# Early conversions, an early gain, early slope tables and a plain fp32 neighbour block in a hybrid decoder layer

## The chip, the cores and the metric

One Trainium2 chip, all 8 of its cores. The time is the device time of the slowest core, in microseconds (us). The matrix engine is TensorE (PE in the profile), then VectorE (DVE), ScalarE (ACT), GpSimd (POOL) and SyncE (SP), which issues most of the DMAs. Everything is float32 in memory.

## What is computed

One layer of a decoder on 1024 prompt positions and 8 single decode positions, model width 1024. Cut to what matters here:

```python
def rmsnorm(x, g):
    y = x * lax.rsqrt(jnp.mean(x * x, axis=-1, keepdims=True) + EPS)
    return y * g

def merge_and_ffn(x, a, b, ga, gb, w_oa, w_ob, w_out, ln2_g, w_up, w_down):
    h = jax.nn.sigmoid(ga) * (a @ w_oa) + jax.nn.sigmoid(gb) * (b @ w_ob)
    x = x + h @ w_out
    xn = rmsnorm(x, ln2_g)
    return x + jnp.square(jax.nn.relu(xn @ w_up)) @ w_down

u, v, q, k, va, ga, gb = split(rmsnorm(x, ln1_g) @ w_in)
a = gelu(u) * (tril(sgu_w) @ rmsnorm(gelu(v), sgu_norm_g) + sgu_b)     # chunks of 128 positions, 8 groups
b = attention(q, k, va)     # 16 heads, 4 kv heads, window 128, a sink per head, bias -slope(h) * distance
y = rmsnorm(merge_and_ffn(x, a, b, ga, gb, ...), lnf_g)
```

## The kernel before, in words

**Tiling.** Each core owns 128 prompt positions and one decode position (a tile of 130 columns with a pad). It streams all weights from memory once, in 132 chunks of 512 KB; a chunk is 512 rows by 256 columns of a weight matrix. Two chunks (down: eight) make a pair of 128-column output tiles, and the pairs are numbered p through the stages v (pairs 0 to 3), kv (4, 5), q (6 to 9), u, ga, gb, oa, ob, out, up and down. Chunks 0 to 7 are v, 8 to 11 are kv.

**Precision.** TensorE gets each weight as a high part (`w_hi`, fp32r) and a rest (`w_lo`, fp16). ScalarE makes the high part of a chunk from the raw one (`high`, recorded at line 357 as every copy of ScalarE is), VectorE makes the rest (`rest`, line 547). A few high parts are made by VectorE (line 545). The activations are split the same way (`x_cat` holds high and low part side by side, `x_16` a 16-bit copy). Per chunk TensorE runs eight matmuls with `w_hi` (line 1197) and eight with `w_lo` (line 1204).

**Order of the work.** Every engine has its own program, written out over the chunks c. There are 8 slots of raw weights and 8 of converted ones. `split_by(c)` (line 86) says up to which chunk the conversions are made by the time of chunk c: before, two ahead at first and up to seven ahead from chunk 15 on. In each engine's loop, iteration c does, in this order, what the next pair's start asks for (`early`, `first_half`), taking out a finished pair (`take_out` on ScalarE, `add` on VectorE, line 605), the conversions up to `split_by(c)`, and then the rest (`second_half`). Engines run their programs strictly in order. SP loads chunk c into slot c mod 8 when `lo_ready` says that the rest of chunk c - 8 is made (line 317).

**The opening.** SP issues the first half of x, chunk 0, the second half, chunk 1, chunk 2, the neighbour's x (`xp`), chunks 3 to 5, the column `mask_col` and the sinks (`nsink`, lines 328 and 329), and the next chunks. ACT issues the gains (line 368). ScalarE squares x (line 378), TensorE sums the squares (line 1000), VectorE makes the variance (lines 569, 570), GpSimd takes it to the power -1/2 (`rsqrt`, line 821), TensorE spreads it over the partitions (lines 1007, 1008), VectorE multiplies x with gain and spread (eight operations, line 585), ScalarE copies the high part, VectorE makes the low one (line 590) and the 16-bit copy (line 556). Then chunk 0 can start.

**The neighbour block.** Attention needs K and V of the 128 positions before the core's own. `keys_values_before` (in `between`, ahead of pairs 4 and 5, chunks 8 and 10) computes them from the neighbour's x, split in three forms (`xp_hi`, `xp_lo`, `xp_16`), with 24 matmuls a pair (lines 1020, 1021, 1024). The squares of the neighbour's x are made and folded on GpSimd (lines 825, 804), and TensorE sums two tiles of them ahead of pair 2 (line 1032).

**The norm of v.** Ahead of pair 8 (chunk 16) TensorE sums its squares (line 1000), VectorE makes the variance at its iteration 16, GpSimd the power, and ahead of pair 9 (chunk 18) TensorE spreads it (line 1007).

**The bias tables.** `distances` makes `dist` from `mask_col` on GpSimd ahead of pair 2 (lines 831 to 841), and `slope_biases(g)` multiplies it with the slopes of four heads into `alibi` (line 845): table 0 in stage kv, tables 1 to 3 two pairs ahead of the scores of their group. VectorE adds them to the scores (`mask`, lines 614 and 616). GpSimd also normalises the probabilities (line 852), adds the mixing's bias (line 932) and makes the decode bias (line 937).

## Time and profile before

| | |
|---|---|
| median of 2 runs | 304.71 us (304.69 to 304.73) |
| the profiled execution's own time | 304.37 us |
| its span (slowest core) | 302.7 us |
| spans of all cores | 299.6 to 302.7 us |
| mean granted TensorE clock, by core | 0.944 to 0.951 |
| busy: PE, DVE, ACT, POOL | 253.7 (84%), 251.1 (83%), 193.6 (64%), 128.8 (43%) us |
| DMA | 73.07 MB, mean 241 GB/s |
| chain that ended last | PE 36%, DVE 19%, ACT 16%, issue 13%, POOL 12%, DMA 2% |

The span runs from the first to the last instruction of a core; the execution's own time holds 1.7 us around it. Busy shares are means over stages with different limits, so a part of the change is judged by the rows of the stage where it lies. The line of an instruction can be that of a helper: all copies of ScalarE have line 357.

### The profile page before, as it was taken

The page shows a single profiled execution, that of the slowest core. Times are in us where ns is not written, and L with a number is a line of the kernel's source. Part 1 is how long each engine was busy: PE and PEld are TensorE (multiplying, and loading weights), DVE is VectorE, ACT ScalarE, POOL GpSimd, SP SyncE. Part 2 cuts the span into 40 slices and gives each one's busy share as a digit, 9 for nine tenths or more (in the row PEclk, how much of TensorE's full clock was granted, in tenths as well). Part 3 has the DMA queues.
Part 4 walks back from the last instruction along what each step waited for, and adds up shares of the span by engine and source line. Part 5 has one row for each costly group of instructions (what it writes and reads, how often), then busy time and mean ns, then how long its engine had stood idle before and what let it go on. Part 6 is the DMA issues. An engine that isn't in the chain of part 4 may idle for free.

```text
span 302.7 us, 6246 instructions; the slowest of 8 cores (299.6 to 302.7 us)
## 1 busy us (share of the span) xinstructions
PE 253.7 (84%) x2418; PEld 235.3 (78%) x2418; DVE 251.1 (83%) x346; ACT 193.6 (64%) x309; POOL 128.8 (43%) x123
## 2 busy tenths in 40 slices
PE   2457999789979769799997793999988898899972
PEld 2356999779968658689896693999977798799972
DVE  0477899987599999998887866697999999999842
ACT  3328658846948777786945774568666663966720
POOL 1340569051090831333358186204666667316041
PEclk9999799959989998999999798699999999999996
DMA  7985799999846746789898686688999999799801
GB/s 184 305 306 182 212 302 324 289 225 333 271 156 166 233 152 228 193 263 280 263 298 262 201 271 204 191 261 241 279 256 293 272 283 289 206 296 336 282 0 70
DMA packets 21197, 73.07 MB, mean 241 GB/s; under 512 B 3024, under 2 KB 3152, under 8 KB 21168
## 3 DMA queue, kind: packets, MB, share of 16 engines
q1 hardware_dynamic: 21024, 72.66, 78.9%
q8 instruction: 19, 0.31, 0.4%
q14 instruction: 10, 0.08, 0.1%
q10 hardware_dynamic: 144, 0.02, 0.0%
HBM read 71.86 MB, written 1.06 MB: 241 GB/s over the span
## 4 chain that ended last, share of the span: by engine, by line
PE 36%; DVE 19%; ACT 16%; issue 13%; POOL 12%; DMA 2%; DVEq 0%; POOLq 0%; SPq 0%; ACTq 0%
PE ps L1197 20%; ACT w_hi L357 11%; PE ps L1204 9%; DVE w_lo L547 9%; POOL relu L857 2%; DMA x<-x_own 2%; DVE relu L629 2%; PE ps L1000 2%; ACT low_sums L357 1%; POOL prob L852 1%; POOL tmp L902 1%; PE ps L993 1%; POOL h_a L946 1%; POOL x L907 1%; POOL tmp L911 1%
## 5 line engine op out<-in xcount | busy, mean ns | idle before, releaser
L547 DVE SCALAR_TENSOR_TENSOR w_lo<-raw,w_hi 128x1024 f16<-128x1024 f32 x132 | 180.4, 1383 | 24.6 <-ACT w_hi L357 24.3
L357 ACT ACTIVATE w_hi<-raw 128x1024 fp32r<-128x1024 f32 x129 | 132.5, 1050 | 6.3 <-DMA raw<-weights 6.2
L1197 PE MATMUL ps<-x_cat,w_hi 128*128 128x260 f32 x608 | 100.5, 312 | 13.9 <-DVE x_cat L590 3.9
L1197 PEld LDWEIGHTS ps<-x_cat,w_hi 128*128 128x128 f32 x608 | 85.5, 207 | 17.6 <-issue 6.4
L1204 PE MATMUL ps<-x,w_lo 128*128 128x130 f16 x608 | 51.5, 230 | 0.6 <-DVE w_lo L547 0.5
L357 ACT ACTIVATE low_sums<-ps 128x260 f32<-128x260 f32 x54 | 20.5, 379 | 39.4 <-PE ps L1204 39.3
L1204 PEld LDWEIGHTS ps<-x,w_lo 128*128 128x128 f16 x608 | 37.7, 103 | 4.9 <-DVE w_lo L547 1.0
L1197 PE MATMUL ps<-r_cat,w_hi 128*128 128x260 f32 x256 | 38.6, 293 | 0.6 <-DVE tmp L605 0.6
L1197 PEld LDWEIGHTS ps<-r_cat,w_hi 128*128 128x128 f32 x256 | 32.7, 189 | 0.8 <-DVE tmp L605 0.7
L852 POOL TENSOR_TENSOR prob<-prob,rden 128x1024 f32<-128x1024 f32 x4 | 11.0, 2750 | 41.0 <-DVE rden L643 41.0
L861 POOL TENSOR_TENSOR r_cat<-relu,r_cat 128x260 fp32r<-128x260 f32 x16 | 24.9, 1557 | 0.0
L857 POOL TENSOR_TENSOR relu<-relu 128x260 f32<-128x260 f32 x16 | 10.0, 627 | 31.4 <-DVE relu L629 31.4
L1204 PE MATMUL ps<-r,w_lo 128*128 128x130 f16 x256 | 20.2, 221 | 2.1 <-DVE w_lo L547 1.4
L357 ACT ACTIVATE r_cat<-relu 128x260 fp32r<-128x260 f32 x16 | 6.7, 422 | 19.2 <-POOL relu L857 19.2
L1204 PEld LDWEIGHTS ps<-r,w_lo 128*128 128x128 f16 x256 | 14.7, 97 | 4.1 <-DVE w_lo L547 2.7
L1197 PE MATMUL ps<-h_cat,w_hi 128*128 128x260 f32 x64 | 11.2, 318 | 4.3 <-POOL h_cat L968 3.4
L821 POOL TENSOR_TENSOR rstd<-var,mhalf 128x2 f32<-128x2 f32 x4 | 4.7, 1164 | 24.0 <-DVE var L570 24.0
L1197 PEld LDWEIGHTS ps<-h_cat,w_hi 128*128 128x128 f32 x64 | 9.4, 212 | 4.9 <-issue 2.8
L401 ACT ACTIVATE prob<-prob,nmax 128x257 f32<-128x257 f32 x16 | 7.9, 499 | 8.1 <-DVE nmax L616 8.1
L915 POOL TENSOR_TENSOR y<-y,x 128x260 f32<-128x260 f32 x3 | 4.1, 1365 | 20.7 <-DVE y L605 20.7
L946 POOL TENSOR_TENSOR h_a<-h_a,ga 128x260 f32<-128x260 f32 x4 | 5.8, 1458 | 11.7 <-DVE h_a L603 11.7
L1204 PE MATMUL ps<-a,w_lo 128*128 128x130 f16 x128 | 10.7, 229 | 0.0
(179 smaller groups left out, 334.7 us busy)
## 6 DMA issues: line engine op xcount, KB each, us to landing
raw<-weights SPq DMA_DIRECT2D x132, 512.0 KB, 6.0
x<-x_own SPq DMA_DIRECT2D x2, 260.0 KB, 4.7
y_out<-y SPq DMA_DIRECT2D x2, 260.0 KB, 2.4
xp<-x_prev SPq DMA_DIRECT2D x1, 512.0 KB, 11.2
mix_w<-sgu_t SPq DMA_DIRECT2D x1, 512.0 KB, 8.6
mix_b<-sgu_b SPq DMA_DIRECT2D x1, 512.0 KB, 8.7
kv_out<-kv SPq DMA_DIRECT2D x1, 260.0 KB, 4.9
kt_dec<-cache_kt SPq DMA_DIRECT2D x1, 128.0 KB, 9.6
```

The costliest lines, as they stand in the source:

```text
L357: return nc.scalar.activation(dst, src, ACT.Copy, scale=scale)
L401: last = nc.scalar.activation(s_, s_, ACT.Exp, scale=-1.0, bias=nmax[:, g % 2, h:h + 1], accum_out=den[:, g % 2, h:h + 1])
L547: stt(out=w_lo[:, c % RING], in0=raw[:, c % RAW], scalar=W_SCALE, in1=w_hi[:, c % RING].bitcast(F32), op0=ALU.mult, op1=ALU.subtract).then ...
L629: stt(out=relu[:, n % RELU], in0=tmp[:, (FIRST["up"] + n) % TMP], scalar=0.0, in1=rstd_b[:, :].unsqueeze(1).to_broadcast([P, 2, TT]), op0= ...
L821: nc.gpsimd.tensor_tensor(rstd[:, n, 0:2], var[:, n, 0:2], mhalf[:, 0:2], ALU.pow).then_inc(rstd_ready, 1)
L852: two(p_, p_, rden[:, g % 2, :].unsqueeze(2).to_broadcast([P, HPG, 2 * P]), ALU.mult).then_inc(probs_ready, 1)
L857: two(relu[:, n % RELU], relu[:, n % RELU], relu[:, n % RELU], ALU.mult).then_inc(r_sq_ready, 1)
L861: two(r_cat[:, 2 * n:2 * n + 2, 1, :], relu[:, n % RELU], r_cat[:, 2 * n:2 * n + 2, 0, :].bitcast(F32), ALU.subtract).then_inc(r_split, 1)
L946: two(h_a[:, tiles(p), :], h_a[:, tiles(p), :], ga[:, tiles(p), :], ALU.mult).then_inc(h_a_ready, 1)
L1000: last = mm(ps[0:rows, bank + col % 2, col:col + 1], src[:, k, :], ones[:, :], start=(k == 0), stop=(k == stop))
L1197: mm(ps[:, slot(p) + j, 0:2 * TT], w_hi[:, c % RING, i, j * P:(j + 1) * P], x_[:, k, :, :].rearrange("p a t -> p (a t)"), start=(k == 0), ...
L1204: last = mm(ps[:, slot(p) + j, 0:TT], w_lo[:, c % RING, i, j * P:(j + 1) * P], x16[:, k, :], start=False, stop=(end and i == KH - 1))
```

## The change

- `split_by(c)` is c + 1 + 7 from the start. Seven chunks are converted in the opening and the eighth in iteration 0.
- SP issues both halves of x first and then the chunks. `mask_col` and the sinks are issued by ACT, around the gains.
- VectorE multiplies x with the gain as soon as both are there (two operations of 4 tiles), ahead of the rest of chunk 0, and with the spread afterwards (two operations).
- GpSimd makes the distances and tables 0 and 1 ahead of `rsqrt(0)`, and tables 2 and 3 right behind it. Its squares of the neighbour's x are gone; ScalarE makes them, and TensorE sums all eight tiles.
- The neighbour block is eight plain fp32 matmuls a pair, of the neighbour's x times the unscaled gain (`xp_g`, made by ScalarE in the opening) with the raw weights. A raw slot of stage kv is loaded anew only when these matmuls are done.

The diff, without the declarations of tiles and semaphores:

```diff
 def split_by(c):
-    return min(NCHUNK, c + 1 + min(AHEAD, 2 + max(c, 0) // 3))
+    return min(NCHUNK, c + 1 + AHEAD)
...
                 if c >= RAW:
                     sp.wait_ge(lo_ready, c - RAW + 1)
+                    if STAGE_OF[CHUNKS[c - RAW][0]] == "kv":
+                        sp.wait_ge(kv_before, CHUNKS[c - RAW][0] - FIRST["kv"] + 1)
                 sp.dma_start(raw[:, c % RAW], weights[c]).then_inc(w_in[c % RAW], 16)
...
                 sp.dma_start(x[:, ks, :], x_own[:, ks, :]).then_inc(x_in[half], 16)
-                load(half)
-            for c in range(2, NCHUNK):
+            for c in range(NCHUNK):
                 load(c)
...
-                if c == 5:
-                    sp.dma_start(mask_col[:, :], prev_mask.to_broadcast([P, 1])).then_inc(small_in, 16)
-                    sp.dma_start(nsink[:, :], sinks.to_broadcast([P, H])).then_inc(small_in, 16)
...
+            act.dma_start(mask_col[:, :], prev_mask.to_broadcast([P, 1])).then_inc(small_in, 16)
             act.dma_start(gain[:, :, :], gains).then_inc(gain_in, 16)
+            act.dma_start(nsink[:, :], sinks.to_broadcast([P, H])).then_inc(small_in, 16)
...
-            for c in range(2):
+            for c in range(3):
                 high(c)
             for half in range(2):
                 ks = slice(half * KH, (half + 1) * KH)
-                act.wait_ge(x_g_ready, KH * (half + 1))
+                act.wait_ge(x_g_ready, half + 1)
                 copy(x_cat[:, ks, 0, :], x_g[:, ks, :]).then_inc(x_hi, 1)
-            for c in range(2, split_by(-1)):
+            for c in range(3, 5):
                 high(c)
+            act.wait_ge(xp_in, 16)
+            nc.scalar.activation(xp_sq[:, :, :], xp[:, :, :], ACT.Square).then_inc(xp_squared, 1)
+            for c in range(5, split_by(-1)):
+                high(c)
+            for k in range(KT):
+                last = copy(xp_g[:, k, :], xp[:, k, :], gain[:, G1, k:k + 1])
+            last.then_inc(xp_gained, 1)
...
-                if c == 2:
-                    act.wait_ge(xp_in, 16)
-                    for k in range(KT):
-                        copy(xp_hi[:, k, :], xp[:, k, :], gain_s[:, G1, k:k + 1]).then_inc(xp_high, 1)
...
+            dve.wait_ge(gain_ready, 1)
+            for half in range(2):
+                ks = slice(half * KH, (half + 1) * KH)
+                dve.wait_ge(x_in[half], 16)
+                tt(x_g[:, ks, :], x[:, ks, :], gain_s[:, G1, ks].unsqueeze(2).to_broadcast([P, KH, TT]), ALU.mult).then_inc(x_gained, 1)
             rest(0)
             variance(0, B_STAT)
             rest(1)
-            dve.wait_ge(gain_ready, 1)
             dve.wait_ge(spread_done, 1)
-            for k in range(KT):
-                stt(out=x_g[:, k, :], in0=x[:, k, :], scalar=gain_s[:, G1, k:k + 1], in1=spread_of(B_STAT),
-                    op0=ALU.mult, op1=ALU.mult).then_inc(x_g_ready, 1)
+            for half in range(2):
+                ks = slice(half * KH, (half + 1) * KH)
+                dve.wait_ge(x_gained, half + 1)
+                tt(x_g[:, ks, :], x_g[:, ks, :], spread_of(B_STAT).unsqueeze(1).to_broadcast([P, KH, TT]), ALU.mult).then_inc(x_g_ready, 1)
...
-                if c == 2:
-                    split_before()
...
-            rsqrt(0)
-            pool.wait_ge(xp_in, 16)
-            chain.link(two(xp_sq[:, :, :], xp[:, :, :], xp[:, :, :], ALU.mult))
-            chain.link(fold(xp_sq, 4))
-            fold(xp_sq, 2).then_inc(sq_ready[0], 1)
...
+            distances()
+            slope_biases(0)
+            slope_biases(1)
+            rsqrt(0)
+            slope_biases(2)
+            slope_biases(3)
...
-                    distances()
...
-                if p == FIRST["kv"]:
-                    slope_biases(0)
-                if p + 2 in SCORES[1:]:
-                    slope_biases(SCORES.index(p + 2))
...
-                pe.wait_ge(xp_split, KT)
-                pe.wait_ge(xp_16_ready, 1)
+                pe.wait_ge(xp_gained, 1)
                 out = ps[:, B_KV, j * CW:(j + 1) * CW]
                 for half in range(2):
                     c = c0 + half
-                    pe.wait_ge(lo_ready, c + 1)
+                    pe.wait_ge(w_in[c % RAW], 16 * (c // RAW + 1))
                     for i in range(KH):
                         k = half * KH + i
-                        mm(out, xp_hi[:, k, :], w_hi[:, c % RING, i, :], start=(k == 0), stop=False)
-                        mm(out, xp_lo[:, k, :], w_hi[:, c % RING, i, :], start=False, stop=False)
-                    for i in range(KH):
-                        k = half * KH + i
-                        last = mm(out, xp_16[:, k, :], w_lo[:, c % RING, i, :], start=False, stop=(k == KT - 1))
+                        last = mm(out, xp_g[:, k, :], raw[:, c % RAW, i, :], start=(k == 0), stop=(k == KT - 1))
...
-                    pe.wait_ge(sq_ready[0], 1)
-                    pe.wait_ge(x_g_ready, KT)
-                    for k in range(2):
-                        last = mm(ps[:, B_STAT, 2:3], xp_sq[:, k, :], ones[:, :], start=(k == 0), stop=(k == 1))
+                    pe.wait_ge(xp_squared, 1)
+                    pe.wait_ge(x_g_ready, 2)
+                    for k in range(KT):
+                        last = mm(ps[:, B_STAT, 2:3], xp_sq[:, k, :], ones[:, :], start=(k == 0), stop=(k == KT - 1))
```

## Rows read from the trace of the kernel before

**Rows 1.** Table of stretches: busy us of each engine, granted clock, DMA share, GB/s

```profile
core 3: us, PE busy (x) PEld busy (x) DVE busy (x) ACT busy (x) POOL busy (x), PEclk, DMA share, GB/s
34.40:41.10 6.70, 6.70 (x69) 6.38 (x68) 5.59 (x6) 5.07 (x7) 6.14 (x8) 1.00 0.97 277
46.00:55.00 9.00, 9.00 (x102) 8.70 (x100) 9.00 (x7) 6.74 (x12) 6.74 (x4) 1.00 0.99 316
63.00:82.00 19.00, 19.00 (x168) 17.80 (x170) 12.83 (x21) 12.30 (x26) 3.74 (x3) 0.87 0.90 277
82.00:125.00 43.00, 33.75 (x301) 29.35 (x299) 42.68 (x70) 30.20 (x55) 21.45 (x8) 0.92 0.63 191
```

**Rows 2.** Timeline, 0 to 30 us, all engines: start, us, what, [idle before]

```profile
0.79 0.40 ACTq L368 DMA_DIRECT2D gain<-gains  x1
...
6.05 0.78 SPq L328 DMA_DIRECT2D mask_col<-prev_mask  x1
...
8.24 0.64 ACT L378 ACTIVATE x_sq<-x 128x520 f32<-128x520 f32 x1 [3.37 <-DMA x<-x_own]
...
8.93 2.14 PE L1000 MATMUL ps<-ones,x_sq 128*128 128x1 f32 x16 [1.81 <-ACT x_sq L378]
...
11.40 1.61 POOL L821 TENSOR_TENSOR rstd<-var,mhalf 128x2 f32<-128x2 f32 x1 [9.15 <-DVE var L570]
...
14.51 2.17 DVE L585 SCALAR_TENSOR_TENSOR x_g<-x,gain_s,ps 128x130 f32<-128x130 f32 x8 [2.06 <-PE ps L1008]
...
16.59 1.53 DVE L590 TENSOR_TENSOR x_cat<-x_g,x_cat 128x520 fp32r<-128x520 f32 x1
...
18.27 2.07 PE L1197 MATMUL ps<-x_cat,w_hi 128*128 128x260 f32 x8 [3.90 <-DVE x_cat L590]
```

**Rows 3.** Timeline, 23 to 55 us, TensorE

```profile
23.64 1.20 PE L1197 MATMUL ps<-x_cat,w_hi 128*128 128x260 f32 x8
...
36.88 0.36 PE L1020 MATMUL ps<-w_hi,xp_hi 128*128 128x256 f32 x1
...
45.43 1.20 PE L1197 MATMUL ps<-x_cat,w_hi 128*128 128x260 f32 x8
...
46.92 1.21 PE L1197 MATMUL ps<-x_cat,w_hi 128*128 128x260 f32 x8
...
54.38 0.72 PE L1000 MATMUL ps<-ones,sq 128*128 128x1 f32 x8
```

**Rows 4.** Timeline, 58 to 66 us, VectorE and TensorE

```profile
60.97 0.14 DVE L569 TENSOR_SCALAR var<-ps 2x1 f32<-2x1 f32 x1
...
63.27 2.10 PE L1197 MATMUL ps<-x_cat,w_hi 128*128 128x260 f32 x8
```

**Rows 5.** The page's DMA issues: size, us from issue to landing

```profile
gain<-gains ACTq DMA_DIRECT2D x1, 16.0 KB, 3.2
...
nsink<-sinks SPq DMA_DIRECT2D x1, 8.0 KB, 14.8
```

**Rows 6.** Timeline, 88 to 108 us, GpSimd and VectorE

```profile
88.20 3.57 DVE L547 SCALAR_TENSOR_TENSOR w_lo<-raw,w_hi 128x1024 f16<-128x1024 f32 x1
...
88.80 1.88 POOL L845 TENSOR_TENSOR alibi<-dist,slopes 128x1024 f32<-128x1024 f32 x1
...
103.98 4.97 POOL L845 TENSOR_TENSOR alibi<-dist,slopes 128x1024 f32<-128x1024 f32 x1
...
107.11 1.86 DVE L614 COPY prob<-nsink 128x4 f32<-128x4 f32 x1
```

**Rows 7.** The converted weights' tile, whole span: ns min/median/max, first and last start

```profile
L547 DVE SCALAR_TENSOR_TENSOR w_lo<-raw,w_hi x132: 1182/1225/3573, 9.9 to 288.7; 128x1024 f16<-128x1024 f32 x132
L357 ACT ACTIVATE w_hi<-raw x129: 1039/1049/1109, 8.8 to 287.5; 128x1024 fp32r<-128x1024 f32 x129
```

**Rows 8.** Line 1060, the mixing's matmuls: ns min/median/max, first and last start

```profile
L1060 PE MATMUL ps<-mix_w,vn x16: 275/275/327, 73.5 to 75.2; 128*128 128x128 f32 x16
```

**Rows 9.** The raw weights' DMAs issued by SP, 0 to 40 us (19 of them)

```profile
DMA to landing us min/median/max: 3.8/7.5/16.1
```

**Rows 10.** Line 614, the copy of four sink columns: ns min/median/max, starts

```profile
L614 DVE COPY prob<-nsink x4: 156/1007/1862, 71.2 to 122.2; 128x4 f32<-128x4 f32 x4
```

More of the change, by code:

```diff
@@ L147, in build_step @@
         x2_cat = place("x2_cat", [P, KT, 2, TT], F32R, at_cat)
-        xp_hi = place("xp_hi", [P, KT, P], F32R, r_prev)
-        xp_lo = place("xp_lo", [P, KT, P], F32R, r_prev + 4 * KT * P)
+        xp_g = place("xp_g", [P, KT, P], F32, r_prev)
         a_cat = place("a_cat", [P, KT, 2, TT], F32R, r_prev)
@@ L175, in build_step @@
         ga, gb = place("ga", [P, KT, TT], F32, r_ga), place("gb", [P, KT, TT], F32, r_gb)
-        xp_16 = place("xp_16", [P, KT, P], F16, r_gb)
         x2, y = place("x2", [P, KT, TT], F32, r_ga), place("y", [P, KT, TT], F32, r_gb)
@@ L556, in to_16 @@
                 return ts(dst, hi.bitcast(F32), F16_MAX, -F16_MAX, ALU.min, ALU.max)
-            def split_before():
-                for k in range(KT):
-                    dve.wait_ge(xp_high, k + 1)
-                    stt(out=xp_lo[:, k, :], in0=xp[:, k, :], scalar=gain_s[:, G1, k:k + 1], in1=xp_hi[:, k, :].bitcast(F32),
-                        op0=ALU.mult, op1=ALU.subtract).then_inc(xp_split, 1)
-                to_16(xp_16[:, :, :], xp_hi[:, :, :]).then_inc(xp_16_ready, 1)
             def variance(n, bank):
```

7 lines of the change are left out of this document (3 added, 4 removed).

## The prediction

> **What bounds the kernel now.** I read the table of stretches first, then the timeline of the opening, then TensorE's line up to 63 us, then VectorE beside GpSimd from 82 to 125 us.
>
> The table of stretches [rows 1] shows that the bound changes with the stage. From 46 to 55 us TensorE and VectorE are both busy all the time and DMA moves 316 GB/s at a share of 0.99. From 63 to 82 us TensorE has no gap (19.00 of 19 us). From 82 to 125 us VectorE is busy 42.68 of 43 us while TensorE has 33.75: there VectorE sets the pace. The change touches three places, so I price those.
>
> The opening [rows 2]: the gain's DMA is the first that ACT issues, at 0.79; the second half of the squares of x waits 3.37 us for its transfer and runs at 8.24, TensorE's second half of the sums runs 8.93 to 11.07, GpSimd's power starts at 11.40, the scaling of x (eight operations, 2.17 us) at 14.51 after the spread, and TensorE starts chunk 0 at 18.27. From the end of the spread (I take 14.43, just ahead of the scaling) to chunk 0 is 3.84 us.
>
> TensorE afterwards [rows 3]: chunk 2 starts at 23.64, the first block of the neighbour's matmuls at 36.88, chunk 10 at 45.43. One chunk without a gap is 46.92 - 45.43 = 1.49 us, so the six chunks 2 to 7 would take 8.94 us and took 13.24: 4.3 us were waits for conversions and the four records of the neighbour's squares.
>
> The wait ahead of chunk 18 [rows 4]: the variance of v runs on VectorE at 60.97, and chunk 18 starts at 63.27, 2.30 us later. That variance stands in VectorE's order behind the rest of chunk 22.
>
> **The change, part by part**, against the profiled execution (span 302.7 us, its own time 304.37 us; the median of the two runs is 304.71, 0.3 more).
>
> *1. ACT's three DMAs and the order of SP.* On ACT the mask takes the gain's place at 0.79; SP took 0.78 us to issue it and ACT 0.40 for the gain [rows 2]. So the gain goes out at 1.6 instead of 0.8 and the sinks at 2.0, ending (at the mask's price) at 2.8; the table load behind them moves too, and is over by 4.1. With the gain's 3.2 us to landing [rows 5] it is there at 4.8 (before: 4.0); with 0.25 for gain_s and 0.64 for each square [rows 2] the squares end at 5.7 and 6.35. The second half of x is no longer behind 512 KB of weights, so the 3.37 us wait goes; the most that is won there is that wait. TensorE's two sums then run back to back, 5.8 to 10.1 (2.14 each), against 11.07 before: 1.0 us earlier. What is late next is GpSimd.
>
> *2. GpSimd ahead of the power.* Before the power stand now the distances and two slope tables. The six operations of the distances lay between 34.4 and 41.1 us, 6.14 us busy with the first piece of table 0 among it, in the old place beside VectorE's conversions [rows 1]. With an idle VectorE I take 1.2 us for the three ahead of the wait for mask and sinks (hidden by that wait) and 1.0 us for the three behind it, since none of them is longer than a quarter of a table; the ends are 0.5 and 4. The sinks land, at the gain's 3.2 us plus issue, at 5.8; the other end is the 14.8 us that they took behind six weight chunks [rows 5], that is 16.8. Two tables at 1.88 [rows 6] end at 5.8 + 1.0 + 3.8 = 10.6. VectorE wants the rest of chunk 0 (1.22 us, [rows 7]) from 8.6 on, behind which stands the variance. The two engines hold each other up where both read SBUF: x_cat's low part took 1.53 us at 16.59 [rows 2] beside GpSimd, though at the rate of the median conversion (1.225 us for 1024 elements) its 520 elements are 0.62. With one such turn each, the power starts at 11.8 and ends at 13.7 at the latest, with the rest of chunk 1 ahead of it; before it ended at 13.01. I take 13.7: 0.7 us later. The ends are 12.5 and 17.
>
> The spread costs the same 1.4 us (13.01 to 14.43), so it ends at 15.1. Then two operations of 0.62 each stand for eight, with ScalarE's copy (0.64) beside the second, and the low part at 0.65: chunk 0 could start 2.2 us behind the spread, not 3.84. But tables 2 and 3 now stand on GpSimd directly behind the power, 13.7 to 17.5, and the low part wants to run at 16.4: it comes at 17.5 and chunk 0 at 18.3. That is what it was (18.27). The 1.0 us that the tables take here is the other end below it: 17.3.
>
> The row of x_cat's low part shows that the loser waits. The Trainium skill, page "SBUF — State Buffer", section "SBUF: two separate sides", says more: the port pair is locked for a whole instruction, by GpSimd or by a VectorE instruction with two SBUF inputs, and the other is blocked until it ends. By that rule the low part gets nothing before table 3 ends, chunk 0 at 18.3; if the two merely shared the port it would be about 17.5. The row of x_cat's low part, 1.53 for 0.62, does not tell the two apart.
>
> *3. Seven slots converted ahead.* ScalarE's 1.05 and VectorE's 1.225 us per chunk [rows 7] do not change in number, they move. Behind the split of x VectorE needs about 1.5 us more for x and then 5 x 1.22 = 6.1 for chunks 2 to 6, so from 18.2 to 26, while TensorE reaches chunk 2 at 23.7 and chunk 4 at 28. Chunks 2 to 7 then run at 1.49 each: 8.94 us. Eight squares' sums on TensorE instead of two: the 8 records at 54.38 took 0.72 [rows 3], so 16 take 1.4 (ends 1.1 and 2.14, what the 16 of the opening took). The squares themselves go from GpSimd to ScalarE (about 1.05, as a chunk's copy; ScalarE is free from 17 us until chunk 1 is done at 23.7), the eight copies of the neighbour's x stay on ScalarE; VectorE loses its eight low parts and a conversion.
>
> *4. The neighbour's block in plain fp32.* Before, two blocks and two chunks lay between 36.88 and 45.43: (8.55 - 2 x 1.49) / 2 = 2.79 us a block of 24 matmuls [rows 3]. After, there are eight with 256 columns. The nearest row is the mixing [rows 8]: 16 records of 128 columns for eight plain fp32 matmuls, 0.11 us a record (73.5 to 75.2). Twice the columns make 8 x 2 x 0.22 = 3.5 us a block; the ends are 2.8 (it costs what it did) and 4.4 (the 275 ns of a record). Added: 0.7 a block.
>
> So chunk 10 starts at 18.3 + 5.37 (chunks 0 and 1, 18.27 to 23.64 before) + 8.94 + 1.4 + 3.5 + 2.98 (chunks 8, 9) + 3.5 = 44.0. Before: 45.43. That is 1.4 us.
>
> *5. The new wait on SP.* Loads 16 and 17 wait for the first block of the neighbour's matmuls (37.5), 18 and 19 for the second (44.0), and behind them in SP's queue stand mix_w and all later chunks. Before, SP waited for conversions alone. ScalarE's copy of chunk 22 needs five more transfers behind 18 (mix_w, 19 to 22). On an empty queue a chunk took 3.8 us to land, the least of the first 19 [rows 9]; at 297 GB/s (mean of 316 and 277, [rows 1]) 512 KB take 1.77. Chunk 22 lands at 44.0 + 3.8 + 5 x 1.77 = 56.7, is converted by 59.0, the variance follows, and chunk 18 starts 2.3 us later: 61.3. Before 63.27: 2.0 us are won. The cover of this wait is thin. What was VectorE's backlog becomes a DMA wait, and each us of later landing of chunk 22 is a us of the stage; at 277 GB/s for all five it is 0.6 us more, at 316 0.6 less.
>
> *6. Tables out of the VectorE stage.* Table 2 ran on GpSimd at 88.80 and the conversion at 88.20 took 3.57 us beside it and the operation ahead of it [rows 6]. Without the table the conversion gets the port at 88.8, ends at 90.0 and not at 91.7: 1.7 us. Table 3 (103.98, 4.97 us with its waits) stood against a copy of four columns at 107.11 that took 1.86 us; the shortest of the four such copies took 0.16 [rows 10], so 1.7 us. VectorE has no gap here [rows 1], so both go to the span: 3.4 us. Below, this is 0 if GpSimd's other operations meet VectorE in their place. Table 1 ran in the stretch where TensorE is the bound and is worth nothing. Behind 125 us nothing is changed, and I let the later stages move as a whole.
>
> **Sum.** 304.37 - 2.0 - 3.4 = 299.0; on the median's footing, 0.3 more: 299.3 us.
>
> **The rivals.**
>
> *B, the opening gives more.* GpSimd finishes the tables ahead of the rest of chunk 0 and loses no turn, so the power starts at 10.3 and chunk 0 at about 15.8 instead of 18.3. Everything up to chunk 18 is then 2.5 us earlier: 296.8. For it: the sums are ready 1.0 us earlier. Against it: 0.3 us lie between the tables' end and the sums' in my count, and both distances and tables are priced without any VectorE beside them.
>
> *C, only the opening counts.* VectorE's stage gives its 3.4 us back, because normalising the probabilities (also GpSimd, 1.9 us) or another table-sized operation meets it elsewhere, or the five transfers run at 277 GB/s and the stage of TensorE at 63 to 82 us starves: 302.7.
>
> *D, the sinks land late; slower.* The mechanism is one wait: GpSimd's third distance operation waits for mask and sinks, and the power of the norm is behind it. If the sinks' 128 small packets land only behind the weights, as before (14.8 us to landing), it is at 16.8; distances and tables 21.6, power 22.4, spread 23.8, chunk 0 at 27.0 instead of 18.3. That is 8.7 us, less the 2.0 and 3.4 that are won: 3.3 slower than before, 308.0. Up to a landing at 8.1 nothing is lost (8.1 + 1.0 + 3.8 + 0.8 is my 13.7), from there us for us, and from 13.5 the kernel is slower than before. For it: the row of the sinks. Against it: they go by ACT's own queue, and the gain landed in 3.2 us there with x under way on SP's.
> By the Trainium skill, page "DMA: Bandwidth & Descriptors", section "Queues, rings and completion order", each DMA engine goes round its queues packet by packet. By that rule the sinks wait for a packet of the weights each and not for six chunks, and D does not happen; the gain's 3.2 us agree.
>
> **How the numbers follow.** Forecast 0.52, B 0.20, C 0.19, D 0.09. What this measurement can tell from no change is 2%, 6.1 us: faster by more is below 298.6. The forecast stands 0.7 above that line, so a bit over a third of its chance lies below (0.18), and with B 0.38 is faster. Slower by over 2% is above 310.8: D with a still later landing, 0.03. Within 2%: 0.59. The range reaches from B with the cheaper ends of 3 and 4 (296.3) to C with the dearer ends and a start one turn of GpSimd later (304.8).
>
> **What would show it.** Right: chunk 0 at 17 to 19 us; no gap on TensorE from chunk 2 to the first neighbour block; that block 3.4 to 3.6 us; SP waiting for it ahead of load 16; chunk 10 near 44, chunk 18 near 61; a VectorE stage from there to 125 that is about 3.4 us shorter. Wrong: the power behind 14.5 us; a landing of the sinks beyond 8; neighbour blocks above 4 us; ScalarE waiting for weights over 1 us a time between 50 and 80 us; conversions of over 3 us still in the VectorE stage.

## The result and the profile after

| | before | after |
|---|---|---|
| median | 304.63 us (10 runs) | 309.25 us (11 runs, 306.72 to 309.93) |
| the profiled execution | 304.37 us | 309.37 us |
| spans of the cores | 299.6 to 302.7 us | 298.0 to 307.6 us |

The ratio is 1.0141, with a 95% interval of 1.0115 to 1.0166: 1.4% slower, where 1.8% faster was forecast. In some executions the cores of one die run at a lower granted clock: the ratio here and below leaves such disturbed executions out and so is what counts, a median can hold them, and of e7 to e10 the table of chunks below takes the six cores whose clock was not lowered.

The first view of the profile after is that of the cores:

```profile
core 0: 307.3 us, clock 0.954
core 1: 301.3 us, clock 0.952
core 2: 299.1 us, clock 0.961
core 3: 307.6 us, clock 0.957
core 4: 298.0 us, clock 0.963
core 5: 305.2 us, clock 0.963
core 6: 305.5 us, clock 0.959
core 7: 298.0 us, clock 0.960
```

The cores lie 9.6 us apart, before 3.1, and the clock does not explain it: it is 0.957 on the slowest core and 0.963 and 0.960 on the two fastest. The mean of the eight spans rose by only 1.2 us (301.5 to 302.7), that of the slowest by 4.9. Of cores 0 and 1, 2 and 3, 4 and 5, 6 and 7, one is at 298 to 301 and the other at 305 to 308. Three cores are faster than the fastest core before; the time is that of the slowest.

The opening of core 3 (timeline, all engines) answers to [rows 2]:

```profile
0.79 0.41 ACTq L365 DMA_DIRECT2D mask_col<-prev_mask  x1
1.23 0.45 ACTq L366 DMA_DIRECT2D gain<-gains  x1
1.71 0.45 ACTq L367 DMA_DIRECT2D nsink<-sinks  x1
...
8.13 0.23 ACT L354 ACTIVATE gain_s<-gain 128x32 f32<-128x32 f32 x1 [4.44 <-DMA gain<-gains]
8.39 1.17 ACT L377 ACTIVATE x_sq<-x 128x520 f32<-128x520 f32 x2
...
9.17 4.17 PE L993 MATMUL ps<-ones,x_sq 128*128 128x1 f32 x32 [9.17 <-ACT x_sq L377]
...
11.62 1.66 POOL L830 TENSOR_SCALAR dist<-dist,mask_col 128x128 f32<-128x128 f32 x1 [7.97 <-DMA nsink<-sinks]
...
17.62 1.69 POOL L818 TENSOR_TENSOR rstd<-var,mhalf 128x2 f32<-128x2 f32 x1
...
23.73 2.07 PE L1185 MATMUL ps<-x_cat,w_hi 128*128 128x260 f32 x8 [3.06 <-ACT w_hi L354]
```

The gain is there only at 8.1, so the squares wait for it although x has come. GpSimd goes on with the sinks at 11.6. The power starts at 17.6, not 11.4, though the variance that it reads was made at 13.6, and chunk 0 starts at 23.73, not 18.27.

TensorE afterwards (timeline) answers to [rows 3, 4]. Chunk 2, the first neighbour block, chunks 8, 10 and 18 start here:

```profile
29.05 1.21 PE L1185 MATMUL ps<-x_cat,w_hi 128*128 128x260 f32 x8
...
39.80 3.67 PE L1012 MATMUL ps<-raw,xp_g 128*128 128x256 f32 x16
...
43.12 1.30 PE L1185 MATMUL ps<-x_cat,w_hi 128*128 128x260 f32 x8
...
49.55 1.30 PE L1185 MATMUL ps<-x_cat,w_hi 128*128 128x260 f32 x8
...
70.49 2.10 PE L1185 MATMUL ps<-x_cat,w_hi 128*128 128x260 f32 x8
```

From chunk 10 to chunk 18 it is 20.9 us, before 17.8. Why, two views of core 3 tell: what SP waited for between 20 and 75 us (in total, times, longest), and the chain of waits (start us, us, what):

```profile
SPq L317 <- PE ps L1012: 16.0, 2, 11.1
...
39.96 3.52 PE ps L1012 x16
...
43.50 0.02 SPq L317
...
43.56 4.44 DMA raw<-weights
...
51.20 1.24 DVE w_lo L549
52.43 0.46 SPq L318
...
53.43 12.74 DMA raw<-weights
...
66.19 1.06 ACT w_hi L354
...
67.35 1.23 DVE w_lo L549
...
68.78 0.71 POOL rstd L818
...
70.56 2.03 PE ps L1185 x8
```

SP stood 16.0 us in two waits for the neighbour's matmuls, 11.1 us of it for the first block. By the chain the first block of matmuls releases SP, SP the load of chunk 16, its landing the copies and rests of the next chunks, and they SP again; the 12.74 us of the last transfer release chunk 22's copy, its rest, the variance of v and chunk 18. The second block (46.23 to 49.9) holds SP too, until 49.97, but is not on this chain. Chunk 15 had landed at 40.0, so from there until chunk 16 was issued at 43.56 no weights were under way. Before, a backlog of VectorE stood ahead of chunk 18: with the conversions alone made earlier (e10 below) chunks 10 to 18 take 14.1 us instead of 18.1. Chunk 22 lands at 66.2.

Two stretches of core 3 and of core 4, in the table of stretches:

```profile
core 3: us, PE busy (x) PEld busy (x) DVE busy (x) ACT busy (x) POOL busy (x), PEclk, DMA share, GB/s
40.00:50.00 10.00, 10.00 (x67) 9.07 (x67) 5.24 (x10) 4.63 (x7) 0.31 (x1) 1.00 0.35 107
50.00:60.00 10.00, 10.00 (x110) 9.46 (x108) 4.01 (x6) 3.55 (x7) 5.37 (x4) 1.00 0.71 220
...
core 4: us, PE busy (x) PEld busy (x) DVE busy (x) ACT busy (x) POOL busy (x), PEclk, DMA share, GB/s
40.00:50.00 10.00, 10.00 (x91) 9.39 (x91) 3.33 (x5) 3.73 (x7) 5.66 (x4) 1.00 0.50 192
50.00:60.00 10.00, 8.84 (x95) 8.33 (x95) 7.52 (x10) 7.99 (x16) 0.87 (x2) 1.00 1.04 361
```

From 40 to 50 us DMA moves 107 GB/s on core 3 and 192 on core 4, where core 3 had 316 from 46 to 55 us before, and core 4 is back earlier. All eight cores together moved 1160 GB/s in that stretch, before 2474; from 50 to 60 us it was 2346, before 2408, and from 60 to 70 us 2327, before 2385. So nothing was caught up by then.

The DMA view shows how two neighbours take turns (GB/s in 40 slices of 0.9 us from 30 us on; core 4 first, then core 5):

```profile
GB/s 410 401 350 155 5 0 0 0 0 18 0 228 387 405 155 0 0 0 0 73 378 405 414 419 410 428 428 410 378 314 314 255 282 237 223 282 296 396 351 362
...
GB/s 428 396 350 273 373 419 419 382 132 9 0 0 0 0 0 18 55 332 310 309 141 18 9 0 36 123 396 246 250 350 346 364 218 232 269 323 287 323 287 332
```

Core 4 goes on at 48 us (slice 21) and gets 378 to 428 GB/s until 56.1; for most of that time core 5 has nothing to load (up to 52.5, the end of slice 25). Core 5 then starts with core 4 at work, gets 396 once and then 218 to 364. Who comes first has the pair's share of the memory to itself, who comes later does not. So 3.4 us between core 4 and core 3 at chunk 0 (20.28 and 23.73) are 4.3 at chunk 10 (45.22 and 49.55) and 9.9 at chunk 18 (60.61 and 70.49).

The mean start of chunks over the cores, from TensorE's timeline of each, is the common yardstick of all that follows (us; "to" is the time from one chunk's start to the other's):

```
kernel                  chunk 0  2 to 8  8 to 10  10 to 18  chunk 18 (min to max)  28 to 44
before                   17.8     15.4     5.8      18.1    62.1 (60.8 to 63.3)     44.5
after                    22.4     14.1     6.4      17.8    65.7 (60.6 to 70.6)     42.2
e1 power first           25.3     14.1     6.4      18.9    69.6 (64.8 to 72.4)     42.2
e2 tables late           15.8     17.6     6.4      19.0    63.7 (61.0 to 66.8)     44.5
e3 split, no wait        21.5     14.7     5.8      13.9    60.9 (59.3 to 64.0)     42.5
e4 blocks early          21.7     17.6     3.0      16.2    63.2 (61.5 to 66.2)     42.5
e5 before + fp32         17.6     14.4     6.4      19.4    62.8 (59.7 to 65.0)     44.9
e6 conv. + gain          16.0     17.5     5.8      14.3    58.6 (56.9 to 61.0)     44.9
e7 before, tables        17.5     15.4     5.8      18.0    61.7 (58.9 to 62.7)     43.1
e8 conv. + gain, tables  15.1     18.2     5.8      14.2    58.2 (57.0 to 61.0)     42.5
e9 split + wait          22.0     15.0     5.8      19.1    66.7 (62.7 to 70.9)     42.1
e10 conversions only     17.9     15.8     5.8      14.1    58.7 (57.5 to 60.6)     44.6
e11 gain only            17.7     15.3     5.8      18.2    61.9 (60.5 to 63.0)     44.7
e12 e8, blocks early     16.7     20.7     3.0      16.2    61.5 (59.4 to 62.5)     42.6
```

The cores also part in it. At chunk 0 the first and the last core lie 1.9 us apart before and 4.2 after, at chunk 18 they lie 2.4 and 10.0 apart. e3, without SP's wait, keeps 4.7 at 4.7; e9, with it, goes from 4.1 to 8.2.

### The profile page after: what moved, and what is told of

Read it like the earlier page. It is cut to its first block, busy times and chain, and to the rows that moved or that the text cites. A ratio compares the mean times of both kernels' runs of the same rounds, so it can differ in the third digit from the quotient of the medians.

```text
span 307.6 us, 6228 instructions; the slowest of 8 cores (298.0 to 307.6 us)
## 1 busy us (share of the span) xinstructions
PE 253.4 (82%) x2414; PEld 234.7 (76%) x2414; DVE 243.1 (79%) x333; ACT 195.6 (64%) x310; POOL 117.0 (38%) x120
## 4 chain that ended last, share of the span: by engine, by line
PE 32%; DVE 16%; ACT 14%; POOL 14%; issue 13%; DMA 9%; ACTq 0%; DVEq 0%; SPq 0%; POOLq 0%
PE ps L1185 17%; ACT w_hi L354 10%; DVE w_lo L549 8%; PE ps L1192 8%; DMA raw<-weights 6%; DMA nsink<-sinks 3%; POOL relu L855 2%; DVE relu L628 2%; POOL x L904 2%; PE ps L986 1%; POOL prob L843 1%; POOL tmp L899 1%; ACT low_sums L354 1%; POOL alibi L836 1%; PE ps L1012 1%
## 5 line engine op out<-in xcount | busy, mean ns | idle before, releaser
L549 DVE SCALAR_TENSOR_TENSOR w_lo<-raw,w_hi 128x1024 f16<-128x1024 f32 x132 | 177.5, 1359 | 29.2 <-ACT w_hi L354 28.4
L354 ACT ACTIVATE w_hi<-raw 128x1024 fp32r<-128x1024 f32 x129 | 133.0, 1051 | 18.7 <-DMA raw<-weights 18.7
L1185 PE MATMUL ps<-x_cat,w_hi 128*128 128x260 f32 x608 | 98.3, 307 | 11.5 <-ACT w_hi L354 3.1
L1185 PEld LDWEIGHTS ps<-x_cat,w_hi 128*128 128x128 f32 x608 | 83.4, 202 | 15.4 <-DVE tmp L604 4.1
L1192 PE MATMUL ps<-x,w_lo 128*128 128x130 f16 x608 | 50.5, 227 | 0.0
L1192 PEld LDWEIGHTS ps<-x,w_lo 128*128 128x128 f16 x608 | 36.8, 101 | 3.9
L855 POOL TENSOR_TENSOR relu<-relu 128x260 f32<-128x260 f32 x16 | 11.1, 697 | 30.4 <-DVE relu L628 30.4
L354 ACT ACTIVATE r_cat<-relu 128x260 fp32r<-128x260 f32 x16 | 6.8, 423 | 19.1 <-POOL relu L855 19.1
L1185 PE MATMUL ps<-h_cat,w_hi 128*128 128x260 f32 x64 | 11.1, 315 | 4.3 <-POOL h_cat L961 3.4
L1000 PE MATMUL ps<-ident,rstd 128*128 128x128 f32 x8 | 2.5, 410 | 11.9 <-POOL rstd L818 11.9
L993 PE MATMUL ps<-ones,x_sq 128*128 128x1 f32 (+1 forms) x32 | 4.2, 258 | 9.2 <-ACT x_sq L377 9.2
## 6 DMA issues: line engine op xcount, KB each, us to landing
mix_b<-sgu_b SPq DMA_DIRECT2D x1, 512.0 KB, 13.9
```

Of the source, the lines that this page charges most:

```text
L354: return nc.scalar.activation(dst, src, ACT.Copy, scale=scale)
L549: stt(out=w_lo[:, c % RING], in0=raw[:, c % RAW], scalar=W_SCALE, in1=w_hi[:, c % RING].bitcast(F32), op0=ALU.mult, op1=ALU.subtract).then ...
L855: two(relu[:, n % RELU], relu[:, n % RELU], relu[:, n % RELU], ALU.mult).then_inc(r_sq_ready, 1)
L1185: mm(ps[:, slot(p) + j, 0:2 * TT], w_hi[:, c % RING, i, j * P:(j + 1) * P], x_[:, k, :, :].rearrange("p a t -> p (a t)"), start=(k == 0), ...
L1192: last = mm(ps[:, slot(p) + j, 0:TT], w_lo[:, c % RING, i, j * P:(j + 1) * P], x16[:, k, :], start=False, stop=(end and i == KH - 1))
```

## The experiments

**Is it the opening?** Two orders of GpSimd. e1, on the kernel after:

```diff
+            rsqrt(0)
             distances()
             slope_biases(0)
             slope_biases(1)
-            rsqrt(0)
             slope_biases(2)
```

> The changed kernel with one edit: GpSimd takes the first power ahead of distances and tables, not behind them. Theory O (the loss sits in the opening: the power waits for the sinks' landing at 11.6 us, the distances and two tables): the power starts at about 13.5 us on every core, where the variance is ready, and not at 15.1 to 18.9; chunk 0 starts at 18.5 to 20 us and not at 20.2 to 24.4; the median falls by 3 to 4 us, to about 305. Theory W (the loss sits in SP's new wait, and the opening only moves where the engines wait): chunk 0 is earlier by 3 to 4 us but chunk 18 is not, and the median stays within 1 us of the changed kernel's 309.

Measured 311.45 us, ratio 1.0221 (1.0196 to 1.0246). The power did run at 13.14 on core 3, as soon as the variance was there, and chunk 0 still came later: 25.3 on the mean, where 18.5 to 20 was expected. Timeline of e1, VectorE, GpSimd and TensorE:

```profile
13.14 1.61 POOL L818 TENSOR_TENSOR rstd<-var,mhalf 128x2 f32<-128x2 f32 x1 [10.89 <-DVE var L564]
...
17.52 7.43 POOL L836 TENSOR_TENSOR alibi<-dist,slopes 128x1024 f32<-128x1024 f32 x4
17.55 7.96 DVE L589 TENSOR_TENSOR x_cat<-x_g,x_cat 128x520 fp32r<-128x520 f32 x1
...
25.66 2.07 PE L1185 MATMUL ps<-x_cat,w_hi 128*128 128x260 f32 x8 [9.54 <-DVE x_cat L589]
```

The four tables run without a gap, 7.43 us, and the low part of x, some 0.65 us of work, ends only when the last is over.

e2, on the kernel after: distances, tables and the DMAs of mask and sinks at their places of before.

```diff
-            distances()
-            slope_biases(0)
-            slope_biases(1)
             rsqrt(0)
-            slope_biases(2)
-            slope_biases(3)
...
-            act.dma_start(mask_col[:, :], prev_mask.to_broadcast([P, 1])).then_inc(small_in, 16)
-            act.dma_start(nsink[:, :], sinks.to_broadcast([P, H])).then_inc(small_in, 16)
```

> The changed kernel with distances, tables and the two small DMAs (mask, sinks) where they were before. Theory O: as with the power first, chunk 0 at 18 to 20 us, and the gain, which is the first on ACT again, lands within 4 us of its issue (6.9 in the changed kernel), so chunk 0 is another 1 to 3 us earlier than with the power first alone. The VectorE stage (chunk 28 to chunk 44) is longer than in the changed kernel by what the tables are worth there: 3.4 us by the prediction, 2.0 us by the difference of the two traces (44.3 before, 42.3 after on core 3). Median by theory O 304 to 306. If the tables cost the opening more than they give later, it is faster than the changed kernel; if not, slower.

Measured 309.73, ratio 1.0137 (1.0099 to 1.0174), as after. Chunk 0 is 6.6 us earlier (15.8) and 3.5 of it are gone by chunk 8: 2 to 8 takes 17.6 instead of 14.1, with ScalarE waiting 1.4 to 3.6 us a core for weights to land from chunk 0 to chunk 8, and none of it after. Another 1.2 go at chunks 10 to 18 (19.0), so that 1.9 us are left at chunk 18, and the tables at their old place cost 2.3. So the late opening may be worth up to 1.9 us of the loss, but not the loss itself: with chunk 0 two us earlier than in the kernel before, chunk 18 is still 1.6 later than there (63.7 against 62.1), and the last core's 3.5 (66.8 against 63.3). No run has the early opening, the tables' gain and SP's wait together, so its exact share is open.

**Is it the neighbour block?** e3, on the kernel after: the block in its three split forms, and with it no wait on SP.

```diff
-                    if STAGE_OF[CHUNKS[c - RAW][0]] == "kv":
-                        sp.wait_ge(kv_before, CHUNKS[c - RAW][0] - FIRST["kv"] + 1)
...
-                        last = mm(out, xp_g[:, k, :], raw[:, c % RAW, i, :], start=(k == 0), stop=(k == KT - 1))
+                        mm(out, xp_hi[:, k, :], w_hi[:, c % RING, i, :], start=(k == 0), stop=False)
+                        mm(out, xp_lo[:, k, :], w_hi[:, c % RING, i, :], start=False, stop=False)
...
+                        last = mm(out, xp_16[:, k, :], w_lo[:, c % RING, i, :], start=False, stop=(k == KT - 1))
```

> The changed kernel with the neighbour block in the split form of before (24 matmuls a pair, VectorE makes the low parts), and so without SP's wait for it. Theory W: loads 16 to 19 no longer wait for TensorE; chunk 18 starts 15.5 us behind chunk 10 on all cores and not 20.3 to 20.9 on the late ones, chunk 10 itself comes 1.3 us earlier (3.4 instead of 2.8 us a block, twice), and the median falls by 4 to 6 us, to 303 to 305. Theory O: only the 1.3 us, 307.5 to 308.

Measured 303.91, ratio 0.9965 (0.9941 to 0.999): the whole loss is gone, though chunk 0 is still at 21.5. Chunks 10 to 18 take 13.9, and chunk 18 starts at 60.9.

e4, on the kernel after: both fp32 blocks ahead of pair 3, so that SP's wait ends earlier.

```diff
-                if STAGE_OF[p] == "kv":
-                    keys_values_before(LAST_CHUNK[p] - 1, p - FIRST["kv"])
+                if p == FIRST["kv"] - 1:
+                    for j in range(2):
+                        keys_values_before(LAST_CHUNK[FIRST["kv"] + j] - 1, j)
```

> The changed kernel with both neighbour blocks ahead of pair 3 (chunk 6), still in plain fp32: the same work, but the four raw slots are given back about 7 us earlier for chunks 18 and 19, and about as before for 16 and 17. Theory W: DMA has no gap before load 18, chunk 18 starts 15.5 to 17 us behind chunk 10 on all cores, and the median falls by 3 to 4 us to 305 to 306. Theory O: within 1 us of the changed kernel.

Measured 304.49, ratio 0.999 (0.9962 to 1.0017). The same matmuls and the same wait, met earlier: the loss is gone too. SP issued the load of chunk 18 at 41.4 us on the mean of the cores, in the kernel after at 48.3.

e5, the fp32 block and its wait alone, on the kernel before:

```diff
                     sp.wait_ge(lo_ready, c - RAW + 1)
+                    if STAGE_OF[CHUNKS[c - RAW][0]] == "kv":
+                        sp.wait_ge(kv_before, CHUNKS[c - RAW][0] - FIRST["kv"] + 1)
```

> The kernel before with one part alone: the neighbour block in plain fp32 from the raw weights, with SP's wait for it. Conversions, gain and tables as before. Theory W (SP's wait is what costs): load 18 goes out behind the second block at about 46 to 47 us and not at 39.2, DMA has a gap of some us between 35 and 47, chunk 22 lands near 59 and not 54.9, chunk 18 starts at 64 to 67 us and not at 63.3; the median rises by 1 to 4 us. Rival P (the wait costs only together with the seven conversions ahead, since in the kernel before the slots come free about when the blocks run anyway): chunk 18 within 1 us, the median rises by at most the 1.1 us that the two blocks are longer.

Measured 308.67, ratio 1.0064 (1.0016 to 1.0112): alone the block and its wait cost 0.6%, chunks 10 to 18 take 1.3 us more. Chunk 18 moves by 0.7 us on the mean, which is what was expected if the wait costs much only together with the early conversions.

e9 separates the matmuls from the wait: e3's split block, with SP's wait put back and nothing else changed.

> e3_neighbour_split (split neighbour block, 303.9) with SP's wait for the blocks put back: loads 16 to 19 wait for them though the split form does not read the raw slots after the conversion. It parts the wait from the plain fp32 matmuls. Theory W: the wait makes nearly all of the 5 us between e3 and the changed kernel: DMA of all cores falls to half between 40 and 50 us (1160 of about 2500 GB/s in the changed kernel), chunk 16 to chunk 18 takes 6 to 8 us instead of 3.7, the median is 307 to 308.5. Rival M (the matmuls' 0.65 us a block and their place cost it): within 1 us of e3.

Measured 310.11, ratio 1.0137 (1.0093 to 1.0181), against e3's 0.9965: the wait alone brings the whole loss back. One stretch of core 3, e3 first, then e9:

```profile
40.00:50.00 10.00, 10.00 (x100) 9.57 (x99) 6.49 (x11) 4.49 (x7) 3.41 (x2) 1.00 1.01 322
```

```profile
40.00:50.00 10.00, 10.00 (x99) 9.56 (x97) 6.92 (x11) 5.12 (x8) 0.78 (x1) 1.00 0.31 107
```

The last number, GB/s, is the difference: 322 and 107. The groups by line of the same core (ScalarE's copies of the weights, with the idle time before them), e3 first, say it for its whole span, 11 us more of waiting for weights:

```profile
L354 ACT ACTIVATE w_hi<-raw 128x1024 fp32r<-128x1024 f32 x129 | 132.5, 1051 | 7.4 <-DMA raw<-weights 7.2
```

```profile
L357 ACT ACTIVATE w_hi<-raw 128x1024 fp32r<-128x1024 f32 x129 | 133.0, 1050 | 18.6 <-DMA raw<-weights 18.3 <-PE ps L1209 0.2
```

**What are the other parts worth?** Each on the kernel before. e10, conversions ahead alone:

```diff
-    return min(NCHUNK, c + 1 + min(AHEAD, 2 + max(c, 0) // 3))
+    return min(NCHUNK, c + 1 + AHEAD)
```

> The kernel before with one edit: split_by is seven ahead from the start. If VectorE's backlog was what made chunk 18 wait (third step of the prediction), chunks 2 to 8 take 13 to 14.5 us (15.4 before) and 16 to 18 take 4 us (7.2 before), and the median falls by 1.5 to 2.5 us. If the chip's memory rate of about 2500 GB/s for 8 cores bounds that stretch anyway, chunk 18 comes 1 to 3 us earlier on the mean of the cores but the cores drift apart (spans 5 us and more from each other, 3.1 before), and the slowest one wins less than 1 us.

Measured 306.52, ratio 0.9951 (0.9914 to 0.9987). Chunk 18 comes 3.4 us earlier (58.7), and the spans end 3.2 us earlier on the mean (298.3 against 301.5) in the profiled execution, the shortest of e10's. The ratio of the executions says only 1.5 us, with an interval of 0.4 to 2.6; what becomes of the rest is open.

e11, x first on SP and the gain put on early in two operations, alone:

```diff
                 sp.dma_start(x[:, ks, :], x_own[:, ks, :]).then_inc(x_in[half], 16)
-                load(half)
-            for c in range(2, NCHUNK):
+            for c in range(NCHUNK):
```

> The kernel before with one part alone: x first on SP, gain put on x early in two operations. Chunk 0 starts 1.5 to 2 us earlier (15.8 to 16.3, against 17.8 on the mean of the cores). Chunk 18 waits for VectorE's backlog and not for the opening, so it moves by less than 0.7 us, and the median stays within 0.7 us of before.

Measured 305.24, ratio 0.9988 (0.9957 to 1.0019), chunk 0 at 17.7 against 17.8, where 1.5 to 2 us were expected: nothing. With x ahead of it, chunk 0's weights land at 9.2 us on the mean and not at 6.8, and VectorE makes the variance behind their rest; the power starts at 11.7, before at 11.5.

e7, tables 1 to 3 all at the place of table 1, on the kernel before:

```diff
-                if p + 2 in SCORES[1:]:
-                    slope_biases(SCORES.index(p + 2))
+                if p + 2 == SCORES[1]:
+                    for g in range(1, NG):
+                        slope_biases(g)
```

> The kernel before with one edit: tables 2 and 3 run right behind table 1 at about 67 to 73 us, where TensorE is the bound, and not at 88.8 and 104. It prices the sixth step of the prediction without the opening. By the step: chunk 28 to 44 is 3.4 us shorter than 44.3, median 301.2. By the difference of the traces: 2.0 us shorter, median 302.6. If other GpSimd work takes the tables' place against VectorE: within 0.5 us of before.

Measured 304.52, ratio 0.9959 (0.9915 to 1.0003); chunks 28 to 44 take 1.4 us less, where 2.0 or 3.4 was expected. The interval just includes no change, the stage does show it.

**What is best?** e6, e10's and e11's parts together, with the squares of the neighbour's x on ScalarE (e3 with tables and small DMAs as before):

> The kernel before with the seven conversions ahead and the early gain (with x first on SP and the squares on ScalarE), without the fp32 block and without early tables. Beside e3_neighbour_split, which has the early tables too, it prices them. If the early tables give more in the VectorE stage than they cost the opening: slower than e3 (303.9) by 1 to 2 us, chunk 28 to 44 at 44.3 us instead of 42.3. If the opening loses more: chunk 0 at 15 to 17.5 us instead of 19.9 to 24.6, and the end 1 to 2 us ahead of e3, at 302 to 303.

Measured 304.65, ratio 0.9954 (0.9904 to 1.0004), no different from e3's 0.9965 within the intervals.

e8 is e6 with e7's tables:

> e6_conv_gain and e7_before_tables together: seven conversions ahead, early gain, split neighbour block, tables 1 to 3 in one go where TensorE is the bound. If the two gains add: e6 less what e7 gains on before, 300 to 301.5, and faster than before by over 1%. If DMA is what bounds chunks 2 to 8 once chunk 0 starts at 15 to 17 us (in e2_tables_late chunks 2 to 8 took 14.1 to 19.7 us where 8.9 would do), the early gain is worth nothing and it ends at e7's time.

Measured 303.46, ratio 0.9859 (0.98 to 0.9918): faster than both kernels, and the largest gain of all runs.

e12 is e8 with the fp32 blocks of e4 in place of the split ones:

> e8_conv_gain_tables (303.5, 1.4% faster than before) with the neighbour block in plain fp32, both blocks ahead of pair 3 as in e4. VectorE and ScalarE lose the split of the neighbour's x (2.9 and nothing), TensorE gains 1.3 us, and the raw slots of kv are held until about 42 us. If VectorE's load matters there: faster than e8 by up to 1 us. If the held slots matter: slower than e8 by 1 to 2 us, with a dip of DMA between 30 and 45 us.

Measured 302.92, ratio 0.9905 (0.9871 to 0.9939). The intervals of e8 and e12 overlap, so which is better is open. That fp32 pays here is not shown: against e8 chunks 2 to 8 take 2.5 us more (the blocks now lie there), 8 to 10 take 2.8 less, and 10 to 18 take 2.0 more.

## Why the prediction was wrong, step by step

**Step 5, SP's wait, is the step that failed.** I took its cover for thin and then priced the way down as if each core had the memory to itself: from the end of the second block, 3.8 us for the first landing and 1.77 us per transfer at 297 GB/s, chunk 22 at 56.7. On core 3 it landed at 66.2, 9.5 later. Of that, 5.6 are the block's end (49.55 instead of 44.0), 0.4 until SP's issue at 49.97, 1.5 the landing of chunk 18 at 55.2 (5.3 us after issue), and 2.1 the five transfers, 2.19 us each, that is 240 GB/s. The 12.65 us from the block's end to chunk 22's landing are 13.1 on the mean of the cores from SP's issue of chunk 18 on, but 10.7 on core 4 and 16.2 on core 3.

The 5.6 us of the block's end are nearly all the opening's: chunk 0 was 5.4 us late on core 3 (steps 1 and 2). That the step is this one all the same, the runs show. Without the wait (e3) chunk 18 starts at 60.9, about the 61.3 of the forecast, though chunk 0 is at 21.5; with the wait put back (e9, 1.0137 against 0.9965) it is at 66.7; and e4 shows that it is the time at which the wait ends. The wait made a late block into late weights, which nothing covered.

What I did not ask is what the other cores do meanwhile. From 40 to 50 us the eight cores moved 13.1 MB less than before, which is 1.64 MB or 3.1 chunks a core, and up to 70 us none of it was brought back. And the wait makes the cores drift apart: 4.2 us between the first and the last at chunk 0 become 10.0 at chunk 18, where e3 keeps its 4.7. So a mean of 17.8 us from chunk 10 to 18, near the 17.3 of the prediction, covers 15.4 on core 4 and 20.9 on core 3, and its nearness is luck. One core's way was priced at one rate; the slowest core counts, at the rate that is left for it. How much of the time the drift alone costs no run shows, since none holds the cores together.

The price of the wait depends on what else stands there. In e5, where VectorE's backlog of before is still in place, it adds 1.3 us to chunks 10 to 18 (18.1 to 19.4) and 0.6% to the time; in e9, with the conversions ahead, it adds 5.2 us over e3 (13.9 to 19.1) and 1.7%. The early conversions took the backlog away (step 3, right), and the wait took its place.

e3 also shows that the forecast would have missed without the wait: chunk 18 was on time, and the ratio is 0.9965 and not 0.982. Its cores end at 299.2 us on the mean, 2.3 ahead of before, but the slowest at 302.2, so the skew between the cores eats most of it. The prediction has no term for that.

The Trainium skill, page "HBM Reference", section "Specifications (TRN2)", states that two NeuronCores share one memory domain, that each gets about 358 GB/s when both stream, and that one alone measures more. The trace agrees in kind: core 4 got 378 to 428 while its neighbour had nothing to load, and from 50 to 60 us the four pairs of neighbours had 217 + 383, 342 + 220, 361 + 218 and 254 + 351. Where all eight streamed at their best (e10, 30 to 40 us) a core held 317 to 334, less than the page's figure, and the measurement decides. Whether the limit lies in the pair or in the chip these rates do not tell.

**Step 1, ACT's DMAs, missed.** The gain was to land at 4.8 and landed at 8.1, 6.9 us after its issue and not 3.2; over the cores it was 5.3 to 7.7, and in e2 and e6, where it goes out first, 2.9 to 4.3. Its place behind the mask costs more than its 0.4 us of issue, and x comes later too: its second half took 4.9 to 7.5 us to land, in e2 3.6 to 4.4. The DMA issues of the page (size, us to landing) answer to [rows 5]:

```profile
gain<-gains ACTq DMA_DIRECT2D x1, 16.0 KB, 6.9
...
nsink<-sinks ACTq DMA_DIRECT2D x1, 8.0 KB, 9.7
```

TensorE's sums took 4.17 us as worked out, but ended at 13.3 and not 10.1. About half of what is lost in the opening is gone by chunk 8 anyway, as e2 shows.

**Step 2, GpSimd ahead of the power, missed.** The power was to end at 13.7 and ended at 19.3, beyond the dearer end of 17. The sinks landed at 11.4, not 5.8, and behind them stood 6 us of distances and tables, so chunk 0 came 5.4 us late. This is rival D's mechanism; by D's own count a landing at 11.4 costs 3.3 us and leaves the kernel faster than before, and e2, without it (and without the tables' gain), is as slow. I had also judged the port between VectorE and GpSimd rightly as a loss of a turn, but e1 shows that the turn is not given between two GpSimd operations in a row. The rule cited there, page "SBUF — State Buffer", section "SBUF: two separate sides" of the Trainium skill, agrees with the trace in that VectorE's operation waited; the 7.96 us row goes further, as it waited over four GpSimd operations. The other rule cited, of the Trainium skill's page "DMA: Bandwidth & Descriptors", section "Queues, rings and completion order", agrees as far as the sinks' 9.7 us are below the 14.8 of before; it did not keep them short.

**Step 3, seven slots ahead, held.** TensorE had no gap from chunk 2 to the first block, and chunks 2 to 8 took 14.1 us on the mean (8.94 + 1.4 + the block of 3.5 is 13.8). Alone (e10) it is worth 0.5%.

**Step 4, the fp32 block, held.** 3.5 us were forecast; from the first block's start to the start of chunk 8 it is 3.32 on core 3, and the piece in the chain has 3.52. Chunks 8 to 10 grew by 0.6 us (5.8 to 6.4), for a forecast of 0.7.

**Step 6, the tables, was right on VectorE, and a part of it was lost again on TensorE.** Forecast 3.4 us. The conversion of chunk 32, which took 3.57 us beside a table, took 1.72, and the copy of sink columns that took 1.86 took 0.15:

```profile
95.76 1.72 DVE L549 SCALAR_TENSOR_TENSOR w_lo<-raw,w_hi 128x1024 f16<-128x1024 f32 x1
...
112.83 0.15 DVE L613 COPY prob<-nsink 128x4 f32<-128x4 f32 x1
```

That is 1.85 and 1.71 us: from the conversion of chunk 32 to that of chunk 39 VectorE needs 18.7 us instead of 22.3 on the mean of the cores, and TensorE's chunks 28 to 40 take 33.0 to 33.9 us instead of 36.6 (37.2 on core 0). But chunks 28 to 44 took only 2.3 less on the mean (44.5 to 42.2), and 1.4 in e7. What is lost lies at chunk 40, where TensorE waits for GpSimd's normalised probabilities. Core 3, before and then after, timeline and stretch of the two us from there (the granted clock is the number after the engines' busy times):

```profile
124.10 1.09 PE L993 MATMUL ps<-ident,prob 128*128 128x128 f32 x8 [2.05 <-POOL prob L852]
124.95 1.20 PE L1197 MATMUL ps<-x_cat,w_hi 128*128 128x260 f32 x8
...
124.00:126.00 2.00, 1.90 (x17) 1.86 (x17) 2.00 (x10) 1.51 (x7) 0.04 (x1) 1.00 0.94 233
```

```profile
128.13 1.97 PE L986 MATMUL ps<-ident,prob 128*128 128x128 f32 x8 [3.63 <-POOL prob L843]
129.75 1.90 PE L1185 MATMUL ps<-x_cat,w_hi 128*128 128x260 f32 x8
...
128.10:130.10 2.00, 1.97 (x9) 1.97 (x10) 2.00 (x9) 1.58 (x7) 0.00 (x0) 0.50 0.85 246
```

TensorE comes to this wait earlier than before and stands 3.6 us instead of 2.05. On seven of the eight cores its granted clock is then at 0.50 (1.2 GHz), at once or within two us, where it stayed at 1.00 (2.4 GHz) before, and chunks 40 to 44 take 8.4 to 9.4 us instead of 7.7. Core 5 kept its clock after the same wait, took 7.7, and has the whole gain (40.7 for 28 to 44). Core 0 of the kernel before had a wait of 3.59 us there, lost its clock too and took 8.7. The prediction has no term for it.

**The rivals.** B (more opening) fell with steps 1 and 2. C's reason did not hold: the opening did not win, and of the tables' 3.6 us about a third was given back, by the granted clock and not by another operation of GpSimd. D's mechanism happened in part and was not the cause; that its 308.0 us lies nearest to the 309.25 measured is luck. What decided was in none of them: step 5's thin cover, gone on all eight cores at once. Of the signs of being wrong, three showed: the power behind 14.5 us, the sinks' landing beyond 8, and ScalarE waiting for weights over 1 us a time between 50 and 80 us (2.0, 3.2 and 2.3 us on core 3). A conversion of over 3 us in the VectorE stage (chunk 31, 3.12 us) was there before as well (3.11).

## What to carry to other kernels

A wait put on the queue that streams the weights is priced by what the shared memory does not make up afterwards, and for the slowest core, not for one core alone: first ask whether the other cores stop at the same time, and what now stands where the wait will stand (e5 against e9). An earlier start is worth little where the weights are not there yet (e11, e2). Table-sized GpSimd work belongs where TensorE is the bound and VectorE has slack, and not in a row ahead of a VectorE operation that the critical path waits for (e1). Where TensorE comes earlier to a wait for another engine, price the longer wait and the clock behind it too.
